# Turning q, k and the FFN's product by DMA instead of by matmuls in a two-layer encoder kernel

## The chip, the cores and the metric

One core of a Trainium2 chip runs the whole program. The metric is device time in microseconds, the median of three runs, beside one profiled execution from which all rows here come. PE is TensorE, DVE VectorE, ACT ScalarE, POOL GpSimd and SP the engine that only issues DMAs.

## The reference, in short

Two layers over 256 tokens of width 1024, all in float32. Each layer computes

```python
h = rms_norm(x); z = h @ w_in            # q,k,v of branches A and B, pool channels, gates
q, k = rope(rms_norm(q)), rope(rms_norm(k))   # per head of 64
ya = attention_A(q, k, v) @ w_a; yb = attention_B(...) @ w_b; yc = pool(u) @ w_c
x = x + (g0*ya + g1*yb + g2*yc) @ w_out
h2 = rms_norm(x)
x = x + (silu(h2 @ w_gate) * (h2 @ w_up)) @ w_down      # inner width 2816
```

Branch A has 8 query heads and 2 key heads, branch B 12 of each.

## The kernel before, in words

The weights come as a stream of 136 units of 1 MiB, 68 for each layer, in a ring of four slots. Each unit is 128 x (4 x 512) float32. ScalarE rounds it to float32r (w_hi, L499), VectorE subtracts to get the rest (w_lo, L643, in place of the raw weights), and TensorE multiplies hi by hi, hi by the low part of the activations (L917, L919) and low by hi (L928), for both halves m = 0, 1 of 128 tokens. That makes 24 matmuls of 512 columns for a unit. A unit t of a layer is a step in the program of every engine: units 0 to 25 are z (13 chunks of 512 columns, two units each), 26 to 30 the branches, 31 to 34 w_out, 35 to 56 the FFN's gate and up (11 chunks f0 to f10, two units each), 57 to 67 w_down. The order of work is written out by hand: in step t ScalarE and VectorE split unit t + 2, and turns_before(t) and turns_within(t) (L118 to L134) say which activations are turned there.

Turning means that [tokens, channels] becomes [channels, tokens], as TensorE needs it. TensorE does it by transposes against an identity matrix (L950) into PSUM banks 6 and 7. For q and k ("qk", nine batches, 17 tiles of 128 channels for two token halves) it reads zqk after VectorE's rotate and norm_rotated, and ScalarE copies the bank to qkT (L518). scores() waits for that. For the FFN ("hidden") VectorE makes the product in hid (L884, L889), TensorE transposes it with four matmuls, ScalarE copies the bank to hT_hi (L514) and VectorE subtracts for hT_lo (L679). Chunk i is turned before unit 38 + 2i. w_down, from unit 57, reads chunks 2q and 2q + 1 in its unit q < 5, and the last chunk in its unit 5.

REGIONS are the six parts of q and k: 8, 2, 4, 8, 8 and 4 heads, with the steps in which each token half is rotated, (2,3), (4,4), (5,5), (6,7), (8,9) and (10,11). rotate(t) starts with the sums of squares; GpSimd makes the norms from them with power() (L433, L435); norm_rotated stands in the next step of VectorE's program and waits for them.

SP loads the stream in a loop of the machine: it waits until unit u - 4 is done, then issues unit u into its slot. Instructions of one engine, SP's waits too, are carried out in order.

Of the kernel before, what the change touches and what calls it, by code (L numbers as in the profile page):

```python
# [18 lines left out]
BF16 = mybir.dt.bfloat16  # L19
ALU = mybir.AluOpType  # L20
# [75 lines left out]
    6: [("qk", 0)], 7: [("qk", 2)], 14: [("qk", 6)],  # L96
# [5 lines left out]
    0: [("mix_x", 2), ("mix_x", 3)], 6: [("qk", 1)],  # L102
    10: [("qk", 3)], 11: [("qk", 4)], 12: [("qk", 5)], 14: [("qk", 7)], 15: [("qk", 8)],
# [34 lines left out]
QK_BATCH = [(0, 2), (2, 2), (4, 1), (5, 2), (7, 2), (9, 2), (11, 2), (13, 2), (15, 2)]  # L138
SCALED = ("mix_x", "mixed", "ffn_x")
SPLIT = ("o", "merged", "hidden")  # L140
PLAIN = ("qk", "probs", "pool")
# [6 lines left out]
def plan_banks():  # L148

    order = {b: [] for b in range(8)}  # L150

    def pair(first, name):
        for m in range(MT):
            order[first + m].append((name, m))

    for c in range(Z_CHUNKS):
        pair(2 if c in (0, 2, 4) else 0, f"z{c}")
    order[2] += [("o", 0), ("o", 2)]
    order[3] += [("o", 1), ("o", 3)]
    for i in range(ATT):  # L160
        order[4 + i % 2].append(("s", i))
    for first, name in ((4, "C0"), (0, "C1"), (4, "A0"), (2, "B0"), (0, "B1"), (4, "A1"), (2, "W0"), (0, "W1")):
        pair(first, name)
    for i in range(FC):
        pair(2 * ((i + 1) % 2), f"f{i}")
    pair(X_BANKS[0], "D0")
    pair(X_BANKS[1], "D1")
    n = 0
    for t in range(UNITS):
        for b in turns_before(t) + turns_within(t):  # L170
            if b[0] != "o":
                order[6 + n % 2].append(b)
                n += 1
    assert n % 2 == 0
    use = {name: (b, k) for b, names in order.items() for k, name in enumerate(names)}
    return order, use, {b: len(names) for b, names in order.items()}
# [33 lines left out]
def build(nc, x, stream, params, b_gate, eye, angles, pooling, mask, out):  # L210
# [3 lines left out]
    with ExitStack() as ctx:  # L214
# [28 lines left out]
        aT_lo = sb("aT_lo", [P, KT, SEQ], F32R)  # L243
        qkT = sb("qkT", [P, QTILES, SEQ])
# [6 lines left out]
        pool_mat = sb("pool_mat", [P, MT, POOL_G, SEQ])  # L251
        mixT_hi = sb("mixT_hi", [P, POOL_G, SEQ], F32R)
# [16 lines left out]
        hT_hi = sb("hT_hi", [P, KF, SEQ], F32R)  # L269
        hT_lo = sb("hT_lo", [P, KF, SEQ], F32R)  # L270
# [45 lines left out]
        sig_done = sem("sig_done")  # L316
        vchain = sem("vchain")
# [58 lines left out]

        block = ctx.enter_context(nc.Block())
# [3 lines left out]
        @block.sync  # L381
        def _(sp):
            def first_piece(k):
                sp.dma_start(w_raw[:, 0, k, :], stream_v[0:P, NC * k:NC * k + NC]).then_inc(piece_landed[k], 16)

            sp.dma_start(x_sb[:, 0, 0:NC], xv[:, 0, 0:NC]).then_inc(x0_loaded[0], 16)
            first_piece(0)
            sp.dma_start(x_sb[:, 1, 0:NC], xv[:, 1, 0:NC]).then_inc(x0_loaded[1], 16)
            for k in range(1, UK):
                first_piece(k)  # L390
            sp.sem_inc(unit_landed[0], 16)
            sp.dma_start(x_sb[:, :, NC:D], xv[:, :, NC:D]).then_inc(x1_loaded, 16)
            for s in range(1, RING):
                sp.dma_start(w_raw[:, s, :, :].rearrange("p k n -> p (k n)"), stream_v[s * P:s * P + P, :]
                             ).then_inc(unit_landed[s], 16)
            with sp.Fori(1, DEPTH * UNITS // RING) as turn:
                for s in range(RING):

                    sp.wait_ge(unit_done, turn * RING + (s + 1))
                    sp.dma_start(w_raw[:, s, :, :].rearrange("p k n -> p (k n)"),  # L400
                                 stream_v[bass.ds((turn * RING + s) * P, P), :]
                                 ).then_inc(unit_landed[s], 16)

            ov = out.rearrange("b (p m) d -> (b p) m d", m=MT)
            for half, first in enumerate(X_BANKS):
                for m in range(MT):
                    sp.wait_ge(bank_free[first + m], DEPTH * USES[first + m] + 1)
                    cols = slice(NC * half, NC * half + NC)
                    sp.dma_start(ov[:, m, cols], x_sb[:, m, cols]).then_inc(out_done, 16)
            sp.wait_ge(out_done, 16 * 2 * MT)  # L410

        @block.gpsimd
        def _(pool):
# [30 lines left out]

            def load_bias(lay, g):
                if g >= 2:
                    for m in range(MT):
                        wait_emptied(pool, lay, (f"z{GATE_CHUNK + g - 2}", m))
                pool.dma_start(bias_sb[:, g % 2, :],
                               gate_v[lay * 6 + g:lay * 6 + g + 1, :].to_broadcast([P, NC])  # L450
                               ).then_inc(bias_loaded[g % 2], 16)

            for lay in range(DEPTH):
# [9 lines left out]
                n = 0  # L463
                for name, _, hs, first, _, _, _ in REGIONS:

                    mul, eps = (1.0, HD * EPS) if name[2] == "q" else (1.0 / HD, EPS)
                    for m in range(MT):
                        pool.wait_ge(head_sums, lay * TURNED + (n + 1))
                        h = slice(first, first + hs)
                        power(lay, 2 + n, (rs[:, m, h], rs_in[:, m, h], neg_half[:, m, h]),  # L470
                              ss[:, m, h], mul, eps, head_norms)
                        n += 1
# [6 lines left out]
                load_params(min(lay + 1, DEPTH - 1))  # L479

        @block.scalar
        def _(act):
# [20 lines left out]
            def turn(lay, name):  # L503
                kind, i = name
                if kind in SCALED:
                    n = SCALED_TURNS.index(name)
                    wait_emptied(act, lay, name)
                    src = scratch[:, NC * (n % 2):NC * (n % 2) + NC]
                    nc.scalar.activation(turn_dest(name, True), turn_view(name, src), ACT.Copy  # L509
                                         ).then_inc(turn_hi, 1)  # L510
                    return
                wait_full(act, lay, name)
# [3 lines left out]
                elif kind == "qk":  # L516
                    first, k = QK_BATCH[i]
                    free(nc.scalar.activation(qkT[:, first:first + k, :].rearrange("p k n -> p (k n)"),  # L518
                                              B(name)[:, 0:k * SEQ], ACT.Copy), name)
                elif kind == "probs":  # L520
                    free(nc.scalar.activation(probsT[:, i % 2, :], B(name)[:, :], ACT.Copy), name)  # L521
                else:
                    free(nc.scalar.activation(pooledT[:, 2 * i:2 * i + 2, :].rearrange("p k n -> p (k n)"),
# [104 lines left out]
        def _(dve):  # L628
# [40 lines left out]
            def low_turn(lay, name):  # L669
# [3 lines left out]
                if name[0] in SCALED:  # L673
# [3 lines left out]
                                            ).then_inc(turn_lo, 1)  # L677
                else:
# [143 lines left out]
            for lay in range(DEPTH):  # L822
# [3 lines left out]
                for t in range(UNITS):  # L826
# [52 lines left out]
                    if 0 <= i < FC and odd:  # L879

                        made = []
                        for m in range(MT):
                            dve.wait_ge(sig_done, lay * 2 * FC + (2 * i + m + 1))
                            made.append(link(nc.vector.scalar_tensor_tensor(  # L884
                                scratch[:, 2 * NC + 256 * m:2 * NC + 256 * m + 256], B((f"f{i}", m))[:, 0:256],
                                rstd[:, 1, m:m + 1], sg[:, i % 2, m, :], ALU.mult, ALU.mult)))
                        for m in range(MT):
# [12 lines left out]
        def _(pe):  # L900
# [41 lines left out]
            def transposes(lay, name):  # L942
                kind, i = name
                if kind == "o":
                    return
# [24 lines left out]
                elif kind == "qk":  # L970
                    first, k = QK_BATCH[i]

                    region = (0, 0, 1, 2, 3, 3, 4, 4, 5)[i]
                    pe.wait_ge(rotated, lay * TURNED + 2 * (region + 1))
                    for j in range(k):
                        for m in range(MT):
                            last = turn(P * (2 * j + m), zqk[:, m, P * (first + j):P * (first + j + 1)])
# [6 lines left out]
                elif kind == "hidden":  # L984
                    for m in range(MT):
                        wait_emptied(pe, lay, (f"f{i}", m))
                    for k in range(2):
                        for m in range(MT):
                            last = turn(P * (2 * k + m), hid[:, i % 2, m, P * k:P * k + P])
# [17 lines left out]
            def scores(lay, p):  # L1007
# [70 lines left out]
            for lay in range(DEPTH):  # L1078
                for t in range(UNITS):
# [36 lines left out]
                    else:  # L1116
                        q = t - U_DOWN
                        if q < 5:
                            for i in (2 * q, 2 * q + 1):
                                wait_emptied(pe, lay, ("hidden", i))  # L1120
                            last = columns(lay, t, "D0", hT, range(UK * q, UK * q + UK), q == 0, False)
                        elif q == 5:
                            wait_emptied(pe, lay, ("hidden", FC - 1))
# [111 lines left out]
```

## Time and profile before

| | us |
|---|---|
| median of 3 runs | 848.45 (848.27 to 849.31) |
| profiled execution | 849.7 |
| its span, first to last instruction | 847.9 |
| TensorE busy with matmuls | 842.3 |
| VectorE busy | 552.7 |
| ScalarE busy | 420.1 |
| GpSimd busy | 69.2 |

Busy is the union of an engine's instruction times. Matmuls are pipelined, so the time of one row is longer than the distance between two. A lead is how long before TensorE's use a split of weights is ready.

### The profile page before, as it was taken

Reading aid. Unit: us, or ns where it says so; the run is one execution under the profiler, and the core shown is the slowest. Engines: PE = TensorE matmul, PEld = TensorE weight load, DVE = VectorE, ACT = ScalarE, POOL = GpSimd, SP = SyncE. Lnnn points to the kernel's source line nnn. Section 1 sums busy time; section 2 is a strip of 40 time slices with the busy share of each in tenths; the row PEclk is TensorE's granted clock in tenths of the full one; section 3 lists DMA queues with packets and bytes.
Section 4 is the critical chain, followed back from the end, with each engine's and each line's share of the span. In section 5 each row is a group of like instructions: output and inputs, shape, how many; then the busy total and the mean of one; then the engine's idle time right before and its main releaser. Section 6 shows DMA issues by size and latency. Waiting matters only on the chain.

```text
span 847.9 us, 10500 instructions
## 1 busy us (share of the span) xinstructions
PE 842.3 (99%) x4100; PEld 689.4 (81%) x4100; DVE 552.7 (65%) x688; ACT 420.1 (50%) x505; POOL 69.2 (8%) x86
## 2 busy tenths in 40 slices
PE   9999999999999999999999999999999999999998
PEld 7888778888888888888888877778888888888886
DVE  5999565657775656654379984565686666656552
ACT  6766544564354444443456665544744544444330
POOL 1333000000030000000024310000000200000000
PEclk9999999999999999999999999999999999999999
DMA  9745334444546555555455543444445555545551
GB/s 351 269 166 192 130 132 174 162 143 157 197 167 226 199 175 175 195 194 187 172 192 199 180 168 106 168 162 148 163 155 194 193 179 192 192 169 186 198 190 59
DMA packets 23116, 151.60 MB, mean 179 GB/s; under 512 B 2816, under 2 KB 2976, under 8 KB 5664
## 3 DMA queue, kind: packets, MB, share of 16 engines
q1 hardware_dynamic: 21152, 144.71, 48.3%
q0 software_dynamic: 1632, 6.18, 2.0%
q8 instruction: 33, 0.54, 0.2%
q10 hardware_dynamic: 288, 0.08, 0.0%
q14 instruction: 11, 0.09, 0.0%
HBM read 149.91 MB, written 1.05 MB: 178 GB/s over the span
## 4 chain that ended last, share of the span: by engine, by line
PE 98%; ACT 1%; DMA 0%; DVE 0%; SPq 0%; issue 0%
PE bank L917 30%; PE bank L919 29%; PE bank L928 29%; PE bank L950 5%; PE bank L1057 2%; PE bank L1033 1%; PE bank L1024 1%; PE bank L997 1%; DMA x_sb<-in_x_dram 0%; PE bank L1003 0%; DVE w_lo L643 0%; PE bank L1067 0%; ACT w_hi L499 0%; ACT zvu L610 0%; ACT aT_hi L509 0%; ACT probsT L521 0%
## 5 line engine op out<-in xcount | busy, mean ns | idle before, releaser
L643 DVE TENSOR_TENSOR w_lo<-w_raw,w_hi 128x2048 fp32r<-128x2048 f32 x134 | 307.0, 2293 | 128.3 <-ACT w_hi L499 128.0
L917 PE MATMUL bank<-w_hi,aT_hi 128*128 128x512 f32 x832 | 333.3, 401 | 0.0
L919 PE MATMUL bank<-w_hi,aT_lo 128*128 128x512 f32 x832 | 325.0, 391 | 0.0
L499 ACT ACTIVATE w_hi<-w_raw 128x2048 fp32r<-128x2048 f32 x134 | 256.1, 1913 | 100.3 <-DMA w_raw<-in_stream_dram 100.1
L928 PE MATMUL bank<-w_lo,aT_hi 128*128 128x512 f32 x832 | 223.7, 391 | 0.1
L917 PEld LDWEIGHTS bank<-w_hi,aT_hi 128*128 128x128 f32 x832 | 156.6, 188 | 36.0 <-issue 5.0
L928 PEld LDWEIGHTS bank<-w_lo,aT_hi 128*128 128x128 f32 x832 | 155.6, 188 | 33.4 <-DVE w_lo L643 0.6
L919 PEld LDWEIGHTS bank<-w_hi,aT_lo 128*128 128x128 f32 x832 | 156.7, 188 | 30.7
L917 PE MATMUL bank<-w_hi,hT_hi 128*128 128x512 f32 x176 | 68.9, 391 | 0.0
L919 PE MATMUL bank<-w_hi,hT_lo 128*128 128x512 f32 x176 | 68.5, 389 | 0.0
L514 ACT ACTIVATE hT_hi<-bank 128x512 fp32r<-128x512 f32 x22 | 13.2, 598 | 78.1 <-PE bank L950 78.1
L624 ACT ACTIVATE sg<-bank,rstd 128x256 f32<-128x256 f32 x44 | 20.9, 475 | 58.4 <-PE bank L928 52.0
L928 PE MATMUL bank<-w_lo,hT_hi 128*128 128x512 f32 x176 | 47.7, 389 | 0.0
L679 DVE TENSOR_TENSOR hT_lo<-bank,hT_hi 128x512 fp32r<-128x512 f32 x22 | 15.2, 692 | 40.8 <-ACT hT_hi L514 40.8
L521 ACT ACTIVATE probsT<-bank 128x512 f32<-128x512 f32 x32 | 17.4, 595 | 43.6 <-PE bank L950 43.6
L928 PEld LDWEIGHTS bank<-w_lo,hT_hi 128*128 128x128 f32 x176 | 33.0, 188 | 6.9
L919 PEld LDWEIGHTS bank<-w_hi,hT_lo 128*128 128x128 f32 x176 | 33.1, 188 | 6.7
L917 PEld LDWEIGHTS bank<-w_hi,hT_hi 128*128 128x128 f32 x176 | 33.0, 188 | 6.7
L884 DVE SCALAR_TENSOR_TENSOR scratch<-bank,rstd,sg 128x256 f32<-128x256 f32 x44 | 21.1, 481 | 21.2 <-ACT sg L624 21.2
L439 POOL TENSOR_TENSOR sx<-ssx 128x2 f32<-128x2 f32 x4 | 4.0, 1010 | 362.4 <-ACT probsT L547 362.4
L435 POOL TENSOR_TENSOR rs<-rs_in,neg_half 128x8 f32<-128x8 f32 (+2 forms) x24 | 33.2, 1381 | 2.0
L816 DVE TENSOR_TENSOR x_sb<-bank,x_sb 128x512 f32<-128x512 f32 x16 | 10.6, 686 | 28.6 <-PE bank L928 28.6
(97 smaller groups left out, 717.6 us busy)
## 6 DMA issues: line engine op xcount, KB each, us to landing
w_raw<-in_stream_dram SPq DMA_DIRECT2D x135, 1024.0 KB, 4.7
bias_sb<-in_b_gate_dram POOLq DMA_DIRECT2D x12, 256.0 KB, 4.5
par<-in_params_dram POOLq DMA_DIRECT2D x3, 384.0 KB, 3.5
w_raw<-in_stream_dram SPq DMA_DIRECT2D x4, 256.0 KB, 4.9
pool_mat<-in_pooling_dram POOLq DMA_DIRECT2D x1, 1024.0 KB, 8.2
out_dram<-x_sb SPq DMA_DIRECT2D x4, 256.0 KB, 4.0
x_sb<-in_x_dram SPq DMA_DIRECT2D x2, 256.0 KB, 4.0
x_sb<-in_x_dram SPq DMA_DIRECT2D x1, 512.0 KB, 6.2
```

The source lines that it names most:

```text
L435: nc.gpsimd.tensor_tensor(dst[0], dst[1], dst[2], ALU.pow).then_inc(signal, 1)
L499: nc.scalar.activation(w_hi[:, j % RING, :, :].rearrange("p k n -> p (k n)"), w_raw[:, j % RING, :, :].rearrange("p k n -> p (k n)"), ACT. ...
L521: free(nc.scalar.activation(probsT[:, i % 2, :], B(name)[:, :], ACT.Copy), name)
L624: nc.scalar.activation(sg[:, i % 2, m, :], B((f"f{i}", m))[:, 0:256], ACT.Sigmoid, scale=rstd[:, 1, m:m + 1]).then_inc(sig_done, 1)
L643: nc.vector.tensor_tensor(w[0], w[1], w[2].bitcast(F32), ALU.subtract).then_inc(unit_lo, 1)
L679: ins = nc.vector.tensor_tensor(turn_dest(name, False), turn_view(name, B(name)[:, :]), hi, ALU.subtract)
L884: made.append(link(nc.vector.scalar_tensor_tensor(scratch[:, 2 * NC + 256 * m:2 * NC + 256 * m + 256], B((f"f{i}", m))[:, 0:256], rstd[:, ...
L917: nc.tensor.matmul(o, src[0][:, k, tok], w_hi[:, slot, wk + i, :], start=first and i == 0, stop=False)
L919: nc.tensor.matmul(o, src[1][:, k, tok], w_hi[:, slot, wk + i, :], start=False, stop=False)
L928: last = nc.tensor.matmul(o, src[0][:, k, tok], w_lo[:, slot, wk + i, :], start=False, stop=final and i == len(tiles) - 1)
L950: return nc.tensor.transpose(b[:, at:at + P], src, ident[:, :])
L1057: last = nc.tensor.matmul(B(("o", o))[HD * r:HD * r + HD, at:at + w], zvu[:, kt, col(r):col(r) + HD], probsT[:, r, c:c + cw], start=(n == ...
```

## The change

Three things change. First, the FFN's product is no longer transposed by TensorE. GpSimd copies the low and the high 16-bit halves of hid into two planes (two copies), one DMA from SP's queue transposes them, and GpSimd writes the halves back into whole words in hT_raw (two copies). ScalarE and VectorE then make hT_hi and hT_lo from SBUF, in a step that is two later than before. Second, q and k go the same way, in 12 parts a layer (six regions, two token halves): a split copy, a transposing DMA, a join copy into qkT. In step t GpSimd does the head norms of the parts rotated in t, the splits of those of t - 1 and the joins of regions of t - 3. Third, SP's loop is written out, 132 steps, with the transposing DMAs between the loads of weights. The turned halves of q and k lie in the room of zqk; the rooms of halves and turned share the place of qkT, and hT_raw that of hT_lo.

```diff
-    i, odd = divmod(t - U_FFN - 3, 2)
+    i, odd = divmod(t - U_FFN - 5, 2)
     if 0 <= i < FC and not odd:
         out.append(("hidden", i))
...
-            with sp.Fori(1, DEPTH * UNITS // RING) as turn:
...
+            def turn_hidden(lay, i):
+                n = lay * FC + i
+                sp.wait_ge(halves_ready, 2 * (n + 1))
+                if i >= 2:
+                    sp.wait_ge(raw_ready, 2 * (n - 1))
+                b = i % 2
+                sp.dma_start_transpose(turned[:, b, :, :, :, :].rearrange("p m h k t -> p (m h k) t"),
+                                       halves[:, b, :, :, :].rearrange("p m h f -> p (m h f)")
+                                       ).then_inc(halves_turned[b], 16)
+            def turn_heads(lay, r, m):
+                sp.wait_ge(heads_split, lay * TURNED + (MT * r + m + 1))
+                sp.dma_start_transpose(turned_room(r, m).rearrange("p (g t) -> p g t", t=P), split_room(r, m)
+                                       ).then_inc(heads_turned[r], 16)
+            for u in range(RING, DEPTH * UNITS):
+                s = u % RING
+                sp.wait_ge(unit_done, u + 1)
+                sp.dma_start(w_raw[:, s, :, :].rearrange("p k n -> p (k n)"), stream_v[u * P:u * P + P, :]
+                             ).then_inc(unit_landed[s], 16)
+                lay, t = divmod(u - RING, UNITS)
+                i, odd = divmod(t - U_FFN - 2, 2)
+                if lay >= 0 and 0 <= i < FC and not odd:
+                    turn_hidden(lay, i)
+                for n in range(TURNED):
+                    if lay >= 0 and REGIONS[n // MT][-1][n % MT] == t - 1:
+                        turn_heads(lay, *divmod(n, MT))
...
+            def split_heads(lay, n):
+                r, m = divmod(n, MT)
+                first, k = HEAD_TILES[r]
+                pool.wait_ge(rotated, lay * TURNED + (n + 1))
+                both = zqk[:, m, P * first:P * (first + k)].bitcast(U16).rearrange("p (f h) -> p h f", h=2)
+                to = split_room(r, m).rearrange("p (h f) -> p h f", h=2)
+                nc.gpsimd.tensor_copy(to, both).then_inc(heads_split, 1)
+            def join_heads(lay, r, m):
+                first, k = HEAD_TILES[r]
+                pool.wait_ge(heads_turned[r], (lay + 1) * 16 * MT)
+                both = qkT[:, first:first + k, P * m:P * m + P].bitcast(U16).rearrange("p k (t h) -> p h k t", h=2)
+                nc.gpsimd.tensor_copy(both, turned_room(r, m).rearrange("p (h k t) -> p h k t", h=2, t=P)
+                                      ).then_inc(heads_joined, 1)
...
+            def hidden_halves(lay, i):
+                b = i % 2
+                for m in range(MT):
+                    wait_emptied(pool, lay, (f"f{i}", m))
+                both = hid[:, b, :, :].bitcast(U16).rearrange("p m (f h) -> p m f h", h=2)
+                for h in range(2):
+                    nc.gpsimd.tensor_copy(halves[:, b, :, h, :], both[:, :, :, h]).then_inc(halves_ready, 1)
+            def hidden_whole(lay, i):
+                b = i % 2
+                uses = (FC + 1 - b) // 2
+                pool.wait_ge(halves_turned[b], 16 * (lay * uses + i // 2 + 1))
+                both = hT_raw[:, 2 * i:2 * i + 2, :].bitcast(U16).rearrange("p k (m t h) -> p k m t h", m=MT, h=2)
+                for h in range(2):
+                    nc.gpsimd.tensor_copy(both[:, :, :, :, h],
+                                          turned[:, b, :, h, :, :].rearrange("p m k t -> p k m t")
+                                          ).then_inc(raw_ready, 1)
...
+                for t in range(U_C0):
+                    (head_norm of the parts of t; split_heads of t - 1; join_heads of regions of t - 3)
...
+                for i in range(FC):
+                    hidden_halves(lay, i)
+                    hidden_whole(lay, i)
...
+                if kind == "hidden":
+                    act.wait_ge(raw_ready, 2 * (lay * FC + i + 1))
+                    nc.scalar.activation(turn_dest(name, True), hT_raw[:, 2 * i:2 * i + 2, :], ACT.Copy
+                                         ).then_inc(turn_hi, 1)
...
+                        if i >= 2:
+                            dve.wait_ge(halves_ready, 2 * (lay * FC + i - 1))
...
                 if p == 0:
-                    wait_emptied(pe, lay, ("qk", 2))
+                    pe.wait_ge(heads_joined, lay * TURNED + 2 * 2)
                 if p == 4:
-                    wait_emptied(pe, lay, ("qk", 7))
-                    wait_emptied(pe, lay, ("qk", 8))
+                    pe.wait_ge(heads_joined, lay * TURNED + TURNED)
```

## Rows read from the trace of the kernel before

**Rows 1.** The page: busy time, share and instructions; the chain by engine.
```profile
PE 842.3 (99%) x4100; PEld 689.4 (81%) x4100; DVE 552.7 (65%) x688; ACT 420.1 (50%) x505; POOL 69.2 (8%) x86
...
PE 98%; ACT 1%; DMA 0%; DVE 0%; SPq 0%; issue 0%
```

**Rows 2.** Groups by line and shape: count, busy us, mean ns, idle before.
```profile
L950 PE MATMUL bank<-ident,hid 128*128 128x128 f32 x88 | 13.2, 272 | 0.0
...
L950 PE MATMUL bank<-ident,zqk 128*128 128x128 f32 x68 | 10.4, 273 | 0.8 <-ACT probsT L521 0.8
...
L518 ACT ACTIVATE qkT<-bank 128x512 f32<-128x512 f32 x16 | 9.6, 600 | 7.5 <-PE bank L950 7.3
```

**Rows 3.** Timeline of TensorE in the FFN: start us, us, instruction.
```profile
256.94 1.08 PE L928 MATMUL bank<-w_lo,aT_hi 128*128 128x512 f32 x4
...
260.14 1.07 PE L928 MATMUL bank<-w_lo,aT_hi 128*128 128x512 f32 x4
...
262.87 1.07 PE L928 MATMUL bank<-w_lo,aT_hi 128*128 128x512 f32 x4
```

**Rows 4.** The same while q and k are turned.
```profile
43.03 1.07 PE L928 MATMUL bank<-w_lo,aT_hi 128*128 128x512 f32 x4
...
46.23 1.08 PE L928 MATMUL bank<-w_lo,aT_hi 128*128 128x512 f32 x4
```

**Rows 5.** Busy us by stretch: its length, engines, granted clock, DMA share, GB/s.
```profile
24.00:85.00 61.00, 61.00 (x287) 50.11 (x286) 58.10 (x103) 38.83 (x54) 20.78 (x24) 1.00 0.56 205
45.00:76.00 31.00, 31.00 (x146) 25.11 (x145) 30.52 (x50) 18.67 (x22) 12.57 (x14) 1.00 0.53 187
76.00:111.00 35.00, 34.61 (x184) 27.01 (x183) 21.23 (x37) 20.40 (x41) 1.55 (x2) 1.00 0.37 135
246.00:405.00 159.00, 159.00 (x725) 131.56 (x725) 93.18 (x86) 68.42 (x63) 6.90 (x7) 1.00 0.55 191
```

**Rows 6.** Timeline of VectorE: splits of weights.
```profile
54.07 2.28 DVE L643 TENSOR_TENSOR w_lo<-w_raw,w_hi 128x2048 fp32r<-128x2048 f32 x1
...
59.59 2.29 DVE L643 TENSOR_TENSOR w_lo<-w_raw,w_hi 128x2048 fp32r<-128x2048 f32 x1
...
83.75 2.29 DVE L643 TENSOR_TENSOR w_lo<-w_raw,w_hi 128x2048 fp32r<-128x2048 f32 x1 [1.75 <-ACT w_hi L499]
```

**Rows 7.** Timeline of TensorE: the first low matmuls of two units.
```profile
68.73 1.07 PE L928 MATMUL bank<-w_lo,aT_hi 128*128 128x512 f32 x4
...
98.39 1.08 PE L928 MATMUL bank<-w_lo,aT_hi 128*128 128x512 f32 x4
```

**Rows 8.** Timeline of GpSimd: the mask's cast, and a small operation.
```profile
21.67 1.03 POOL L460 CAST mask_sb<-gates 128x1024 bf16<-128x1024 f32 x1
...
57.64 0.30 POOL L433 TENSOR_SCALAR rs_in<-ss 128x8 f32<-128x8 f32 x1 [3.44 <-DVE ss L715]
```

**Rows 9.** Timeline in the FFN: a unit's w_hi, and the unit's first matmul.
```profile
270.35 1.91 ACT L499 ACTIVATE w_hi<-w_raw 128x2048 fp32r<-128x2048 f32 x1
...
280.94 0.48 PE L917 MATMUL bank<-w_hi,aT_hi 128*128 128x512 f32 x1
```

**Rows 10.** Timeline of VectorE: a split beside the mask's cast, and one without.
```profile
22.12 2.73 DVE L643 TENSOR_TENSOR w_lo<-w_raw,w_hi 128x2048 fp32r<-128x2048 f32 x1 [1.56 <-ACT w_hi L499]
...
26.67 2.28 DVE L643 TENSOR_TENSOR w_lo<-w_raw,w_hi 128x2048 fp32r<-128x2048 f32 x1
```

**Rows 11.** DMA in the FFN, 281 to 371 us: queue, packets, MB, share; issues.
```profile
q1 hardware_dynamic: 2304, 16.78, 53.0%
...
w_raw<-in_stream_dram SPq DMA_DIRECT2D x16, 1024.0 KB, 4.7
```

**Rows 12.** DMA issues of the page: count, KB each, median us to landing.
```profile
out_dram<-x_sb SPq DMA_DIRECT2D x4, 256.0 KB, 4.0
...
gates<-in_mask_dram POOLq DMA_DIRECT2D x1, 512.0 KB, 8.6
```

**Rows 13.** Waits of SP's queue: us in total, times, longest.
```profile
SPq L400 <- PE bank L928: 732.2, 132, 10.2
```

More of the change, by code:

```diff
@@ L170, in plan_banks @@
         for b in turns_before(t) + turns_within(t):
-            if b[0] != "o":
+            if b[0] not in ("o", "hidden"):
                 order[6 + n % 2].append(b)
                 n += 1
-    assert n % 2 == 0
     use = {name: (b, k) for b, names in order.items() for k, name in enumerate(names)}
@@ L243, in build @@
         aT_lo = sb("aT_lo", [P, KT, SEQ], F32R)
+        with ExitStack() as shared:
+            halves = sb("halves", [P, 2, MT, 2, 256], U16, shared)
+            turned = sb("turned", [P, 2, MT, 2, 2, P], U16, shared)
         qkT = sb("qkT", [P, QTILES, SEQ])
@@ L251, in build @@
         pool_mat = sb("pool_mat", [P, MT, POOL_G, SEQ])
+        with ExitStack() as shared:
+            head_halves = sb("head_halves", [P, MT * QTILES * 2 * P], U16, shared)
         mixT_hi = sb("mixT_hi", [P, POOL_G, SEQ], F32R)
@@ L269, in build @@
         hT_hi = sb("hT_hi", [P, KF, SEQ], F32R)
+        with ExitStack() as shared:
+            hT_raw = sb("hT_raw", [P, KF, SEQ], F32, shared)
         hT_lo = sb("hT_lo", [P, KF, SEQ], F32R)
@@ L316, in build @@
         sig_done = sem("sig_done")
+        halves_ready = sem("halves_ready")
+        halves_turned = [sem(f"halves_turned{b}") for b in range(2)]
+        raw_ready = sem("raw_ready")
+        hidden_ready = sem("hidden_ready")
+        heads_split = sem("heads_split")
+        heads_turned = [sem(f"heads_turned{r}") for r in range(len(REGIONS))]
+        heads_joined = sem("heads_joined")
         vchain = sem("vchain")
@@ L375, in turn_view, with split_room, turned_room @@
             return ap.rearrange("p (k n) -> p k n", k=2)
+        def split_room(r, m):
+            first, k = HEAD_TILES[r]
+            at = 2 * P * (MT * first + m * k)
+            return head_halves[:, at:at + 2 * P * k]
+        def turned_room(r, m):
+            first, k = HEAD_TILES[r]
+            return zqk[:, m, P * first:P * (first + k)].bitcast(U16)
         block = ctx.enter_context(nc.Block())
@@ L462, in _ @@
                                    ).then_inc(pooling_loaded, 16)
[L463 to L472, printed above, removed]
+                for t in range(U_C0):
+                    for n in range(TURNED):
+                        if REGIONS[n // MT][-1][n % MT] == t:
+                            head_norm(lay, n)
+                    for n in range(TURNED):
+                        if REGIONS[n // MT][-1][n % MT] == t - 1:
+                            split_heads(lay, n)
+                    for r, region in enumerate(REGIONS):
+                        if region[-1][1] == t - 3:
+                            for m in range(MT):
+                                join_heads(lay, r, m)
                 for g in range(2, 6):
@@ L943, in transposes @@
                 kind, i = name
-                if kind == "o":
+                if kind in ("o", "hidden"):
                     return
@@ L969, in transposes @@
                         last = turn(P * k, merged[:, m, P * (UK * half + k):P * (UK * half + k + 1)])
[L970 to L977, printed above, removed]
                 elif kind == "probs":
@@ L983, in transposes @@
                         last = turn(P * at, probs[:, i % 2, P * c:P * c + P])
[L984 to L989, printed above, removed]
                 elif kind == "pool":
```

40 lines of the change are left out of this document (23 added, 17 removed).

## The prediction

> **What bounds the kernel now.** I read the page's busy shares and chain first: the matmul row is busy 842.3 us of 847.9, and 98% of the chain that ended last is TensorE [rows 1]. So time is won by taking work from TensorE, and lost where something else arrives later than TensorE wants it. Next came the grouped instructions, for what the removed transposes are [rows 2], then the timeline, for what they cost between matmuls [rows 3, 4]. Then the stages: between 45 and 76 us VectorE is busy 30.52 of 31.00 us, between 76 and 111 us 21.23 of 35, and in the FFN stretch 93.18 of 159 [rows 5]. The first of these is where q and k are rotated, and it is the tight place: the splits of the weights start 5.52 us apart there (54.07, 59.59) [rows 6], the step of a VectorE with no gap, while a unit without transposes takes TensorE 5.44 us (twice the 2.72 between groups of low matmuls in [rows 3]). VectorE lives from its lead. The split that starts at 59.59 and ends at 61.88 is for the unit whose low matmuls start at 68.73: 6.85 us ahead; the one of 83.75 is 12.35 us ahead of 98.39 [rows 6, 7].
>
> The profiled execution took 849.7 us around a span of 847.9; the median shown is 848.45, 1.25 us less. Sums are made against 849.7, and 1.25 is then taken off.
>
> **What goes from TensorE.** 88 transposes of hid and 68 of zqk [rows 2]. In the FFN, groups of low matmuls start 2.72 us apart (260.14, 262.87) and 3.20 apart where four transposes stand between (256.94, 260.14) [rows 3]: 0.48 us for four. Among q and k it is the same, 43.03 to 46.23 [rows 4]. So one costs 0.12 us, not the 0.27 of its own row, since they are pipelined. 88 x 0.12 = 10.6 and 68 x 0.12 = 8.2: 18.8 us off the path. ScalarE also loses 16 copies of 0.6 us and two shorter ones out of PSUM [rows 2]; it is not the bound, and I count nothing.
>
> **What comes to GpSimd.** Per layer 12 splits and 12 joins of q and k: 17 tiles x 2 halves x 128 x 2 token halves = 8704 elements a partition each way, and 4 x 11 copies of 512 elements in the FFN. No row shows a 16-bit copy with a stride. The nearest is the mask's cast, 1024 elements in 1.03 us [rows 8]. Below, a copy costs at least the 0.30 us that GpSimd takes for 8 elements [rows 8]; above, with two passes for each word that is taken apart, I set twice the cast, 2.06. I take 1.03 us for 1024 elements (half of the 24 copies for q and k are smaller), as the row nearest in kind, and keep 2.06 for the range.
>
> In the FFN this is hidden: four copies of 0.5 to 1 us a pair of units (10.9 us), GpSimd otherwise idle (6.9 us busy of 159 [rows 5]), and the products are needed by TensorE five units or more after they are made. The ScalarE and VectorE halves of the turn stand two units later in the program than before, and w_hi of the unit that starts at 280.94 is ready at 272.26, 8.7 us early [rows 9], so a late join of a few us delays nothing.
>
> For q and k it is not. VectorE and GpSimd collide: the split of weights that starts at 22.12, inside the mask's cast (21.67 to 22.70), takes 2.73 us where others take 2.28 [rows 8, 10]. It was held about as long as the cast went on. By the kernel's lines nearly all that VectorE does while q and k are rotated has two operands in SBUF, so I let copies and VectorE share one lane, except for the reductions, some 0.6 of each 5.5 us; about 8 parts in 10 of the copies' time comes on top of VectorE's. The Trainium skill ("SBUF — State Buffer", on the port shared with GpSimd) says that a tensor-tensor operation with both inputs in SBUF and a GpSimd operation that reads SBUF exclude each other, the later one waiting for the end of the first. By that rule all but the reductions collide, and the trace agrees in its one place, 0.45 us; without it the copies would be free for VectorE.
>
> The ledger for one layer, up to the unit that starts near 96: splits up to b_k1's first and joins up to b_q1's come before its weights are split: 8192 + 5632 = 13,824 elements, 13.9 us, of which 8/10 is 11.1. TensorE comes 22 transposes earlier, 2.6 us. Together 13.7 against a lead of 12.35: 1.4 us late. At 66.9, 7168 elements (7.2 us, 5.8 in the way) and 1.2 us of transposes use up the 6.85. So VectorE's lead is just used up. GpSimd itself has the head norms (20.78 us in 24 to 85 [rows 5]), 17.5 us of copies and, for each copy, a wait for the VectorE operation under way (0.5 to 1 us, up to the 2.28 of a weight split): 50 to 62 us in 61. A head norm queued behind a join then comes late, and VectorE's wait before norm_rotated with it, and behind that wait the next weight split. I set this at as much again: 3 us of stall a layer, 6 in all. The bounds are 0 (copies fall into gaps) and what 2.06 us gives (second rival).
>
> **What comes to the DMA queue.** A layer issues 12 transposing DMAs for q and k, six of 256 KB and six smaller, and 11 of 256 KB for the FFN, all on SP's queue among the weights. A MiB of weights occupies the engines 2.98 us (53.0% of 90 us for 16) [rows 11]; so q and k leave 2.46 us a unit, a pair of FFN units 4.9. No row has a transposing DMA. By plain bytes one of 256 KB takes 0.75 us of the engines; from above stand the landing of a plain one of 256 KB, 4.0 us, and the slowest landing of any, 8.6 [rows 12], should nothing overlap. I take 2 us, nearer to bytes because the 4.0 is mostly delay, as 1024 KB land in 4.7 [rows 11]: hidden in both stages. The Trainium skill ("DMA: Bandwidth & Descriptors", on measured facts) gives 261 GB/s for transposes whose rows don't adjoin; an estimate by that page is 1.0 us, by which the DMA rival below would fall away; no trace here tests it.
>
> SP's waits: behind heads_split or halves_ready stand the weights of the next unit. They are issued 5.4 us later, so a GpSimd that is late by less than a unit costs nothing. The written-out loop replaces two-instruction steps that wait for TensorE 732 us in all [rows 13]: nothing.
>
> The other new waits (p = 0 and 4 on heads_joined, pool's copy at unit 16, the products on the halves of two chunks before) end units before they are due, if GpSimd is late by less than one.
>
> **Sum.** 849.7 - 18.8 + 6 = 836.9, and against the median 835.6 us.
>
> **Rivals.**
> *All is hidden.* Copies fall into gaps or are faster than the cast. For it: VectorE was held only 0.45 us by a cast of 1.03. Against it: 30.52 of 31.00 us busy. 849.7 - 18.8 - 1.25 = 829.7.
> *GpSimd becomes the bound while q and k are turned (slower).* One mechanism: the 16-bit copies cost 2.06 us for 1024. The ledger near 96 us: 27.7 x 0.8 + 2.6 - 12.35 = 12.4, and 1.5 for the late norms: 13.9 us a layer, 27.8 in all, so 857.5. It decides from 9.4 us a layer, a copy of 1.6 us. For it: GpSimd's own queue is full even at 1.03, and halves are strided; against it: the cast's one ns an element.
> *Transposing DMAs crowd out weights (slower).* At 4.9 us of the engines each, q and k lack 2.4 us in some seven units, 17 less a lead of some 7.5: 10 a layer, which eats the gain (849); at 8.6 the FFN lacks 3.7 us a pair too, and the sum is near 970. For it: nothing shows such a DMA; against it: plain ones leave room.
> *The change doesn't do what it says:* no transposes stay in the program, so only stalls could return the 18.8 us.
>
> **Chances.** Stall of a few us 0.38 (own range 831 to 843), all hidden 0.27, GpSimd the bound 0.19, DMAs 0.12, a balance near no change 0.04. A measurement tells 0.2% (1.7 us) from no change. Faster: the first two, 0.65; same 0.04; slower 0.31. The range leaves out the far DMA case and the fringes of the others: 828 to 866.
>
> **What would show it.** Right: no L950 rows of hid and zqk, matmul groups in the FFN 2.72 apart throughout, w_lo's lead near zero between 60 and 100 us and again a layer later, TensorE idle there for a few us behind w_lo, VectorE's w_lo rows above 2.3 us. Wrong: gaps in the FFN (weights late, SP's queue waiting for halves), copies of 1024 well over 1.03 us, transposes landing later than 6 us, or no gap at all in the first stage.

## The result, and the profile after

The changed kernel takes 857.52 us, median of 4 runs (856.62 to 858.06), beside 848.69 (848.27 to 849.31) for the kernel before on the same chip: a ratio of 1.0096, 95% interval 1.0081 to 1.0112. The forecast was 835.6 and faster, so it had the wrong sign, though the time lies within its wide range of 828 to 866. The span grew by 8.2 us, 847.9 to 856.1.

The page of the changed kernel: busy time and instructions, the chain by engine, the granted clock in 40 slices, and the DMA packets.
```profile
PE 827.7 (97%) x3944; PEld 677.6 (79%) x3944; DVE 583.8 (68%) x688; ACT 413.4 (48%) x487; POOL 251.3 (29%) x222
...
PEclk9999799999999999999999979999999999999999
...
DMA packets 64526, 161.83 MB, mean 189 GB/s; under 512 B 44224, under 2 KB 44384, under 8 KB 47072
...
PE 80%; DVE 11%; issue 5%; ACT 1%; DMA 1%; POOL 1%; SPq 0%; DVEq 0%; ACTq 0%
```
Beside [rows 1]: TensorE has 14.6 us less work in a span that is 8.2 us longer, VectorE's 688 instructions take 31.1 us more, and VectorE has 11% of the chain. Two slices show the clock below full speed, one a layer.

The next fence has the stretches of the changed kernel, with the columns of [rows 5]: length, busy us and count of PE, PEld, DVE, ACT and POOL, granted clock, DMA share, GB/s.
```profile
24.00:85.00 61.00, 54.15 (x242) 44.05 (x240) 60.24 (x90) 31.20 (x41) 49.26 (x41) 0.97 0.63 205
...
55.00:76.00 21.00, 21.00 (x97) 16.93 (x96) 20.79 (x22) 9.45 (x14) 20.66 (x15) 1.00 0.58 188
76.00:111.00 35.00, 23.87 (x107) 18.80 (x106) 24.10 (x37) 17.06 (x29) 18.34 (x17) 0.80 0.55 174
246.00:405.00 159.00, 159.00 (x710) 131.68 (x708) 105.66 (x97) 76.06 (x74) 58.65 (x51) 1.00 0.67 215
```
And the kernel before between 55 and 76 us:
```profile
55.00:76.00 21.00, 21.00 (x99) 16.91 (x98) 20.73 (x30) 11.91 (x14) 7.54 (x8) 1.00 0.50 176
```
The busy time of VectorE is the same in both, 20.7 and 20.8 us; the count says what happened: 30 instructions before, 22 after. It was full already, and each one now lasts longer. TensorE pays later, between 76 and 111 us, where it works 23.87 of 35 us (34.61 before). The FFN has no gap.

I also timed the stages, each from the first matmul of its first unit to that of the next stage, the last to the end of the span. All figures are us, before and then after, for the two layers:

| units | layer 1 | layer 2 |
|---|---|---|
| 2 to 11 (q, k rotated; the probabilities of pair 0 transposed at the end) | 58.67, 68.57 | 58.91, 69.14 |
| 12 | 8.19, 9.80 | 8.19, 8.91 |
| 13 to 34 | 151.50, 149.51 | 151.50, 149.50 |
| 35 to 56 (gate, up) | 125.51, 120.70 | 125.51, 120.67 |
| 57 to 67 (w_down) | 61.21, 60.73 | 64.59, 64.35 |

The FFN gives back 10.4 us, units 13 to 34 give 4.0, and units 2 to 12 cost 22.5: in all 8.1 more, which is the growth of the span.

The timeline of the changed kernel around the loss: POOL, then DVE, then PE (start us, us, instruction, idle before it and its releaser).
```profile
65.32 2.37 POOL L509 COPY head_halves<-zqk 128x1024 uint16<-128x1024 uint16 x1
...
83.16 1.04 POOL L509 COPY head_halves<-zqk 128x1024 uint16<-128x1024 uint16 x1
84.14 4.59 POOL L516 COPY qkT<-zqk 128x1024 uint16<-128x1024 uint16 x2
...
64.52 2.28 DVE L744 TENSOR_TENSOR w_lo<-w_raw,w_hi 128x2048 fp32r<-128x2048 f32 x1
66.72 1.52 DVE L851 TENSOR_TENSOR zqk<-zqk,rs 128x512 f32<-128x512 f32 x1
...
83.08 1.28 DVE L857 TENSOR_REDUCE neg_max<-bank 128x2 f32<-128x512 f32 x2
84.28 3.27 DVE L744 TENSOR_TENSOR w_lo<-w_raw,w_hi 128x2048 fp32r<-128x2048 f32 x1
...
87.66 1.47 DVE L880 TENSOR_SCALAR probs<-probs,rden 128x256 f32<-128x256 f32 x2
...
89.24 0.62 DVE L880 TENSOR_SCALAR probs<-probs,rden 128x256 f32<-128x256 f32 x2
...
67.63 1.07 PE L1036 MATMUL bank<-w_lo,aT_hi 128*128 128x512 f32 x4
...
89.28 1.94 PE L1058 MATMUL bank<-ident,probs 128*128 128x128 f32 x8 [11.13 <-DVE probs L880]
```
The same three steps of the kernel before:
```profile
75.09 1.28 DVE L753 TENSOR_REDUCE neg_max<-bank 128x2 f32<-128x512 f32 x2
...
78.68 0.62 DVE L776 TENSOR_SCALAR probs<-probs,rden 128x256 f32<-128x256 f32 x2
...
79.41 0.61 DVE L776 TENSOR_SCALAR probs<-probs,rden 128x256 f32<-128x256 f32 x2
...
80.06 1.03 PE L950 MATMUL bank<-ident,probs 128*128 128x128 f32 x8
```
The row maxima of the first head pair's softmax came at 75.09 and now at 83.08, 8.0 us late. The weight split between them and the probabilities is itself held beside the joins (3.27 for 2.28), as are the probabilities (1.47 for 0.62). TensorE begins to transpose the probabilities at 89.28 in place of 80.06, 9.2 late, and since it comes to them sooner it stands still for 11.13 us. The probabilities of a pair come in two batches, and TensorE waits for each by itself. Before, the first was ready at 79.30 and TensorE took it at 80.06; the second was ready at 80.02 for transposes that began at 80.49: leads of 0.8 and 0.5 us. In layer 2 they were ready at 496.83 and 497.55 and taken at 497.05 and 497.70, so there was next to no lead. Counted from unit 2's first matmul, TensorE there begins 9.7 us late (67.6 us for 57.9). The split ready at 66.80 is used at 67.63, a lead of 0.83 us where it had been 6.85 [rows 6, 7]: nearly gone, but in time.

Waits in the changed kernel: us in total, times, longest.
```profile
SPq L436 <- POOL head_halves L509: 85.4, 18, 7.7
SPq L430 <- POOL halves L534: 7.2, 12, 1.6
...
POOL hT_raw L543 <- DMA turned<-halves: 134.5, 22, 8.0
...
PE bank L1058 <- DVE probs L880: 22.8, 2, 11.7
```
Two waits of TensorE, one a layer, make 22.8 us. Grouped instructions of the changed kernel: count, busy us, mean ns, idle before.
```profile
L534 POOL COPY halves<-hid 128x512 uint16<-128x512 uint16 x44 | 74.1, 1711 | 4.5 <-DVE hid L997 4.5
L543 POOL COPY hT_raw<-turned 128x512 uint16<-128x512 uint16 x44 | 33.8, 815 | 134.5 <-DMA turned<-halves 134.5
L509 POOL COPY head_halves<-zqk 128x1024 uint16<-128x1024 uint16 x12 | 29.8, 2482 | 0.0
...
L516 POOL COPY qkT<-zqk 128x1024 uint16<-128x1024 uint16 x12 | 20.0, 1712 | 0.0
L851 DVE TENSOR_TENSOR zqk<-zqk,rs 128x512 f32<-128x512 f32 x12 | 15.8, 1313 | 0.0
```
A split copy has a mean of 2.48 us, but 1.04 at 83.16, where VectorE reads only PSUM (neg_max, 83.08). The product zqk x rs is 0.684 us before and 1.313 now. So each of the two is longer beside the other than by itself.

### The profile page after: what moved, and what is told of

The parts are those of the page before. It is cut to its first block, busy times and chain, and to the rows that moved or that the text cites. A ratio compares the mean times of both kernels' runs of the same rounds, so it can differ in the third digit from the quotient of the medians.

```text
span 856.1 us, 9943 instructions
## 1 busy us (share of the span) xinstructions
PE 827.7 (97%) x3944; PEld 677.6 (79%) x3944; DVE 583.8 (68%) x688; ACT 413.4 (48%) x487; POOL 251.3 (29%) x222
## 4 chain that ended last, share of the span: by engine, by line
PE 80%; DVE 11%; issue 5%; ACT 1%; DMA 1%; POOL 1%; SPq 0%; DVEq 0%; ACTq 0%
PE bank L1025 24%; PE bank L1027 24%; PE bank L1036 24%; PE bank L1058 3%; DVE zqk L851 2%; DVE scratch L834 2%; PE bank L1150 2%; DVE w_lo L744 1%; DVE zqk L838 1%; DMA w_raw<-in_stream_dram 1%; DVE ss L819 1%; DVE zqk L843 1%; PE bank L1126 1%; PE bank L1091 1%; PE bank L1117 1%
## 5 line engine op out<-in xcount | busy, mean ns | idle before, releaser
L744 DVE TENSOR_TENSOR w_lo<-w_raw,w_hi 128x2048 fp32r<-128x2048 f32 x134 | 313.1, 2338 | 128.6 <-ACT w_hi L597 128.2
L534 POOL COPY halves<-hid 128x512 uint16<-128x512 uint16 x44 | 74.1, 1711 | 4.5 <-DVE hid L997 4.5
L543 POOL COPY hT_raw<-turned 128x512 uint16<-128x512 uint16 x44 | 33.8, 815 | 134.5 <-DMA turned<-halves 134.5
L725 ACT ACTIVATE sg<-bank,rstd 128x256 f32<-128x256 f32 x44 | 20.8, 473 | 74.7 <-PE bank L1036 68.2
L509 POOL COPY head_halves<-zqk 128x1024 uint16<-128x1024 uint16 (+2 forms) x24 | 44.9, 1878 | 7.1 <-DVE zqk L851 7.1
L523 POOL DMA_DIRECT2D bias_sb<-in_b_gate_dram x12 | 6.7, 557 | 121.8 <-DVE gates L971 121.8
L1058 PE MATMUL bank<-ident,probs 128*128 128x128 f32 x128 | 18.4, 291 | 22.8 <-DVE probs L880 22.8
```

The lines of the kernel that those rows point to most:

```text
L509: nc.gpsimd.tensor_copy(to, both).then_inc(heads_split, 1)
L534: nc.gpsimd.tensor_copy(halves[:, b, :, h, :], both[:, :, :, h]).then_inc(halves_ready, 1)
L543: nc.gpsimd.tensor_copy(both[:, :, :, :, h], turned[:, b, :, h, :, :].rearrange("p m k t -> p k m t")).then_inc(raw_ready, 1)
L725: nc.scalar.activation(sg[:, i % 2, m, :], B((f"f{i}", m))[:, 0:256], ACT.Sigmoid, scale=rstd[:, 1, m:m + 1]).then_inc(sig_done, 1)
L744: nc.vector.tensor_tensor(w[0], w[1], w[2].bitcast(F32), ALU.subtract).then_inc(unit_lo, 1)
L1058: return nc.tensor.transpose(b[:, at:at + P], src, ident[:, :])
```

## The experiments

Ratios are to the kernel before, timed beside each run (medians 848.71 to 848.92).

| run | median us (range) | ratio, 95% interval |
|---|---|---|
| e1, FFN part alone | 838.11 (837.96 to 838.85) | 0.9869 (0.9851 to 0.9887) |
| e2, q and k part alone | 867.63 (867.27 to 869.42) | 1.0221 (1.0199 to 1.0242) |
| e3, no transposing DMAs for q, k | 856.63 (856.44 to 857.04) | 1.0084 (1.0066 to 1.0102) |
| e4, q, k copies write only | 837.98 (837.50 to 838.36) | 0.9866 (0.9848 to 0.9884) |
| e5, pair 0's softmax a step earlier | 850.89 (850.55 to 852.48) | 1.0032 (1.0021 to 1.0043) |
| e6, branch B's copies late | 847.07 (845.77 to 849.03) | 0.9984 (0.9975 to 0.9994) |
| e7, A by TensorE, B late by DMA | 836.84 (835.50 to 837.67) | 0.9858 (0.9843 to 0.9873) |
| e8, e7 and softmax earlier | 835.66 (835.39 to 836.42) | 0.9850 (0.9836 to 0.9863) |
| e9, filler matmuls in the wait | 852.92 (852.58 to 853.57) | 1.0047 (1.0032 to 1.0063) |
| e10, joins on ScalarE | 848.17 (846.74 to 849.29) | 0.9992 (0.9982 to 1.0001) |
| e11, e7 and joins on ScalarE | 833.36 (833.14 to 834.74) | 0.9815 (0.9802 to 0.9829) |
| e12, e11 and softmax earlier | 834.75 (834.24 to 836.06) | 0.9836 (0.9822 to 0.9849) |

**One part at a time.** e1 puts the q and k batches back on TensorE and ScalarE and drops their copies and DMAs; e2 does the same with the FFN's product.
```diff
 # e1
+    6: [("qk", 0)], 7: [("qk", 2)], 14: [("qk", 6)],
...
+    10: [("qk", 3)], 11: [("qk", 4)], 12: [("qk", 5)], 14: [("qk", 7)], 15: [("qk", 8)],
...
-                    turn_heads(...); split_heads(...); join_heads(...)
 # e2
-    i, odd = divmod(t - U_FFN - 5, 2)
+    i, odd = divmod(t - U_FFN - 3, 2)
...
-                    turn_hidden(...); hidden_halves(...); hidden_whole(...)
```


> Only the FFN's product is turned by DMA; q and k are turned by TensorE as before. Port theory (the loss is all in the stage of q and k, where GpSimd's copies and VectorE's two-operand operations exclude each other): the FFN gives its 88 transposes back, 849 - 10.6 = 838 us, TensorE's clock 1.00 throughout. Rival, each part costs something (split copies of 1.7 us and transposes that land after 5.8 us also hurt the FFN): above 842.

> Only q and k are turned by DMA; the FFN's product is turned by TensorE as before. Port theory: 857.5 + 10.6 = 868 us, with the two idle stretches of TensorE of 11 us and the clock at half for 13.65 us behind each. Rival: if the two parts hurt each other, less than 862.

Against 848.7 us e1 gains 10.6 and e2 loses 18.9; together 8.3 of the 8.8 lost by the whole change. The two parts hardly touch each other, and all of the loss comes with q and k.

**Which resource.** e3 takes the DMAs of q and k away, so that these stay unturned; e4 keeps the DMAs, and GpSimd's 24 split and join copies a layer become as many writes of zeros, which read nothing from SBUF.
```diff
 # e3
-                    turn_heads(lay, *divmod(n, MT))
-                pool.wait_ge(heads_turned[r], (lay + 1) * 16 * MT)
+                pool.wait_ge(heads_split, lay * TURNED + MT * r + MT)
...
-                nc.gpsimd.tensor_copy(both, turned_room(r, m)...).then_inc(heads_joined, 1)
+                nc.gpsimd.tensor_copy(both, split_room(r, m)...).then_inc(heads_joined, 1)
 # e4
-                nc.gpsimd.tensor_copy(to, both).then_inc(heads_split, 1)
+                nc.gpsimd.memset(to, 0).then_inc(heads_split, 1)
-                nc.gpsimd.tensor_copy(both, turned_room(r, m)...).then_inc(heads_joined, 1)
+                nc.gpsimd.memset(both, 0).then_inc(heads_joined, 1)
```


> The changed kernel without the transposing DMAs of q and k: the joins read the split halves where they are, so q and k stay unturned; all copies of GpSimd and their sizes stay. Port theory: no change, 856 to 859 us. DMA theory (the 24 transposes on SP's queue and its waits for the splits, 85 us in all, make weights or joins late): faster by 8 us or more.

> The changed kernel with memsets in place of the split and join copies of q and k (same destinations, zeros, so q and k are zero in the scores); the transposing DMAs stay. GpSimd writes and no longer reads SBUF there. Port theory, reads alone collide: VectorE's product with rs is back from 1.31 to 0.68 us and w_lo to 2.29, the stalls go, 829 to 832 us. Queue theory (GpSimd's own time for 24 instructions and the norms behind them): with memsets about as long as the copies, still above 850.

e3 stays at 856.63: TensorE still waits 11.79 and 11.72 us. So the DMAs, SP's queue and its 85.4 us of waits for split copies are not the cause of the loss. e4 falls to 837.98. Its groups (columns as above):
```profile
L516 POOL MEMSET qkT<- 128x1024 uint16 x12 | 14.5, 1256 | 0.0
...
L509 POOL MEMSET head_halves<- 128x1024 uint16 x12 | 11.4, 946 | 0.0
...
L850 DVE TENSOR_TENSOR zqk<-zqk,rs 128x512 f32<-128x512 f32 x12 | 8.2, 684 | 0.0
```
A write takes GpSimd about as long as a copy without company (0.95 us for the 1.04 of the split; 1.26 for the 1.3 of a join, two of which take 2.57 at 96.92 in the changed kernel, with VectorE idle), and VectorE is back at 684 ns. So it isn't GpSimd's own time for these 24 instructions or an order of semaphores, but GpSimd's reads of SBUF. The Trainium skill ("SBUF — State Buffer", on the shared GpSimd and Vector port) says that a vector operation with two SBUF inputs is shut out only by a GpSimd operation that reads SBUF, the later one blocked until the first is through. By that rule e4 frees VectorE though GpSimd still writes, and e3 does not; both runs agree. The scaling of the probabilities reads only one tensor and one column, and was held too (1.47 for 0.62); no run takes that case by itself.

e4 still missed its 829 to 832 by 6 us. Its stage of units 2 to 11 takes 59.06 and 60.34 us, not less than the 58.67 and 58.91 before, though 18 transposes a layer are gone from it, and TensorE waits 2.1 us for the probabilities in layer 1 (timeline of e4, TensorE) and 3.1 in layer 2:
```profile
80.27 1.36 PE L1057 MATMUL bank<-ident,probs 128*128 128x128 f32 x8 [2.10 <-DVE probs L879]
```
So even with no collision the transposes taken out ahead of the softmax gain nothing: VectorE's chain sets that time, and TensorE only comes early. A smaller part is the weights' arrival: in that stage VectorE stands idle for 0.57 us in layer 1 and 1.07 in layer 2 before a weight split, for a w_hi that ScalarE makes late because its weights had just landed (e4's timelines), waits that the kernel before hasn't. The transposing DMAs on the same queue may be behind them; no run shows it. After the wait in layer 2 the clock is at its lower level for 3.4 us as well.

**Who waits.** If the backlog is worth its 8 to 10 us only because the first softmax has no lead, then moving that softmax in VectorE's and ScalarE's programs ahead of part of the work should give time back (e5), and so should moving the copies behind it (e6).
```diff
 # e5: ScalarE's and VectorE's programs
-                    p = pair_at(t, 0)
+                    p = softmax_at(t)        # pair 0 at PAIR_UNIT - 1
 # e6: SP's and GpSimd's programs
+SPLIT_AT = (3, 4, 5, 5, 12, 12, 12, 12, 13, 13, 13, 13)
+JOIN_AT = (6, 7, 14, 14, 15, 15)
```


> The changed kernel with one difference: the softmax of the first pair of heads (row_max and norm_probs on VectorE, exp on ScalarE) stands one step earlier in the program, ahead of weight splits and of the rotation of b_k1's first half; copies and DMAs are all kept. Theory, first late is the softmax chain behind VectorE's backlog: the wait of 11 us before the transposes of probs falls to 4 to 5 us in each layer and the time to 838 to 845 us. Rival, the weight splits (w_lo, whose lead was 0.8 us) are as late themselves: TensorE then waits for w_lo, and the time stays above 852.

> The changed kernel with the splits, transposes and joins of branch B's q and k moved out of the tight stage: splits in steps 12 and 13, joins in 14 and 15 (scores need them in unit 19); only branch A's copies (5120 elements a partition of them, about 5 us) stay before the first softmax. Port theory: VectorE's backlog at the first softmax falls from 8 us to about 4, TensorE's wait from 11 to 5 or 6, 840 to 847 us. If the loss came from the number of copies wherever they stand: 855 or more.

e5 gives 6.6 us of the 8.8 back, less than expected. The wait in front of pair 0 went to 5.0 us as expected, but a second one appeared, at pair 1's probabilities (waits of e5):
```profile
PE bank L1063 <- DVE probs L885: 15.6, 4, 5.0
```
What of the backlog isn't paid at pair 0 is paid at the next consumer: 2.5 us at pair 1 in layer 1 and 3.1 in layer 2. e6 gives back 10.5 us and still waits 6.0 and 5.9 us. Branch A's copies are left ahead of the softmax, 5 tiles x 256 x 2 = 2560 elements each way; 5.1 us by the forecast's price, of which 8 parts in 10 are 4.1, and TensorE's early arrival, 2.1 to 3.1 us in e4, comes on top: 6.2 to 7.2 us by this estimate, a little above the 6.0 and 5.9. At 847.07 it just reaches the 840 to 847 expected.

**The clock.** In the changed kernel TensorE's granted clock is at its lower level (1.2 of 2.4 GHz) from 81.7 to 95.3 us and from 501.5 to 515.2: it fell while TensorE stood still (78.2 to 89.3 in layer 1) and rose again when it had worked for 6 us. e9 fills the wait with 90 small matmuls into the bank that the probabilities will overwrite.
```diff
+                    if i == 0:
+                        for _ in range(90):
+                            nc.tensor.matmul(b[0:MT * HEADS, 0:MT * HEADS], neg_half..., neg_half..., start=True, stop=True)
```


> The changed kernel, and TensorE does 90 small matmuls of no use (about 0.11 us each, some 10 us) where it otherwise idles before the first pair's probs. If the clock's fall to half behind the idle stretch costs what the rows of the changed kernel suggest (about 3 us a layer: probs' transposes 1.94 for 1.03 us, the first weights' matmuls 3.56 for 1.9), 857.5 - 5 = 851 to 853 us with a clock of 1.00. If the clock costs nothing: 857 or, with some filler too much, 858.

The clock then stays at 1.00 throughout, and 4.6 us come back, some 2.3 a layer; the rest of the loss is the wait. Where the clock differs, from the first transpose of the probabilities to unit 13, the two traces are 2.5 us apart in layer 1 (11.39 and 8.93) and 1.6 in layer 2 (10.50 and 8.91).

**Better versions.** e7 leaves branch A's five tiles, which the first softmax needs, to TensorE, and turns B's twelve by DMA behind it; e10 does the changed kernel's joins of q and k on ScalarE; e8, e11 and e12 combine them.
```diff
 # e7
+    6: [("qk", 0)], 7: [("qk", 2)],         # and ("qk", 1): A by TensorE
+SPLIT_AT = (None, None, None, None, 12, 12, 12, 12, 13, 13, 13, 13)
+JOIN_AT = (None, None, 14, 14, 15, 15)
 # e10, e11
-                nc.gpsimd.tensor_copy(both, turned_room(r, m)...).then_inc(heads_joined, 1)
+                nc.scalar.activation(both, turned_room(r, m)..., ACT.Copy).then_inc(heads_joined, 1)
 # e8 (e7), e12 (e11)
+                    p = softmax_at(t)
```


> Branch A's q and k (10 transposes a layer) are turned by TensorE again, branch B's by DMA in steps 12 to 15, the FFN's product by DMA. Nothing of GpSimd's is added before the first softmax, and no gap there. Port theory: the FFN-only kernel's 838.1 less the 16 transposes a layer that stood behind the first softmax, 32 x 0.12 = 3.8: 834.3 us; the 8 a layer that stood before it gain nothing, because VectorE's norm_probs already ended just as TensorE wanted it. If these count too: 832.4. If copies hurt also in steps 12 to 15: 838 or more.

> As the kernel before it in this list, and the first pair's softmax one step earlier as well. If the softmax chain is what hides the 8 transposes that stood before it: up to 1 us a layer faster than that kernel, 832.4 to 834.3 us. Rival: VectorE now waits about 3 us for the scores at the start of step 10, which costs more than it gives: slower than it by 1 us or more.

> The changed kernel with the joins of q and k on ScalarE at the same steps; splits stay on GpSimd. Port theory: half of the reads that collide with VectorE are gone, the wait before the first probs falls from 11 us to 6 or 7 and the time to 844 to 850 us. Rival, ScalarE is in order and waits for the transposing DMA ahead of its weight splits: w_hi late, 857 or more.

> Branch A's q and k by TensorE, branch B's and the FFN's product by DMA, branch B's joins on ScalarE (the kernel e7_a_pe_b_late with that one change; there four joins held norm_probs in the first layer, a gap of 1.5 us). Port theory: 1 to 2 us faster than e7_a_pe_b_late, 834 to 835.5 us, the stretch of units 13 to 34 at 150.1 us or less in both layers.

> As e11, and the first pair's softmax one step earlier. Port theory: 1 us or so faster than e11 and 1 to 2 us than e8, 833 to 834.5 us.

e7's median is 1.3 us below e1's, but the two intervals overlap, and it misses the 834.3 expected by 2.5. Its units 2 to 11 take as long as e1's (59.04 and 58.93 us for 59.08 and 58.92), as the expectation had it; the miss is in units 13 to 34, 151.53 and 150.10 us where e11 has 149.52. What is left of the collision is in e7's timeline, GpSimd, VectorE, TensorE:
```profile
102.71 6.16 POOL L521 COPY qkT<-zqk 128x1024 uint16<-128x1024 uint16 x4 [6.16 <-DMA zqk<-head_halves]
...
102.88 3.27 DVE L753 TENSOR_TENSOR w_lo<-w_raw,w_hi 128x2048 fp32r<-128x2048 f32 x1 [0.90 <-ACT w_hi L602]
...
106.26 1.99 DVE L889 TENSOR_SCALAR probs<-probs,rden 128x256 f32<-128x256 f32 x2
...
108.39 0.63 PE L1067 MATMUL bank<-ident,probs 128*128 128x128 f32 x4 [1.06 <-DVE probs L889]
```
Four joins in a row hold a weight split and then another pair's probabilities. e10 takes the joins away from GpSimd: the wait of TensorE falls from 11.1 and 11.7 to 7.5 and 7.4 us, a little more being left than expected, and the time by 9.4, to that of the kernel before. Of what is left, 2.1 to 3.1 us are TensorE's early arrival as in e4, and the splits on GpSimd keep the rest. In e11 both changes meet, and it has the lowest median, 833.36 us, 0.6 below what was expected. Its groups:
```profile
L629 ACT ACTIVATE qkT<-zqk 128x1024 uint16<-128x1024 uint16 x8 | 10.3, 1359 | 0.0
...
L860 DVE TENSOR_TENSOR zqk<-zqk,rs 128x512 f32<-128x512 f32 x12 | 8.2, 684 | 0.0
```
And ScalarE's joins beside a weight split, in the timeline of e11:
```profile
97.20 3.81 ACT L629 ACTIVATE qkT<-zqk 128x512 uint16<-128x512 uint16 x4
...
97.35 2.29 DVE L753 TENSOR_TENSOR w_lo<-w_raw,w_hi 128x2048 fp32r<-128x2048 f32 x1 [4.14 <-ACT w_hi L590]
```
The split takes 2.29 us there, for 3.27 beside GpSimd's joins in e7. The products are at 684 ns, and the longest wait of TensorE for probabilities is 0.7 us. An earlier softmax adds nothing to it: e12 was expected to be 1 us faster and isn't. Its units 2 to 11 take 57.70 us in both layers (58.16 and 58.93 in e11), but units 13 to 34 take 151.36 (149.52), where waits of 1.0 us and less return at pair 1. e8 adds the same to e7, and its interval overlaps e7's; at 835.66 it misses the 832.4 to 834.3 expected.

## Why the prediction was wrong

- *FFN.* Forecast 10.6 us off the path, measured 10.4 by stages and 10.6 by e1. Right, and so is what was to hide the rest: groups of low matmuls start 2.72 apart (266.61, 269.33, 272.05), no gap. The split copies there have a mean of 1.71 us for 512 elements, over three times the half microsecond taken and above its upper end of 1.03; GpSimd works 58.65 of 159 us, where 6.9 and four copies of up to 1 us a pair gave at most 51. It was covered all the same.
- *Transposes of q and k.* 8.2 us of work did leave TensorE, but only the 16 a layer from unit 12 on could shorten the kernel: 4.0 us in units 13 to 34, with two waits of 0.39 us that went along with them [rows 2], and about 0.5 a layer in unit 12, hidden there by the slower clock (8.19 us before, 7.74 and 7.72 in e9). The other 18 a layer, 2.2 us by the same 0.12, stood ahead of a point whose time VectorE sets; e4 shows it. TensorE only got there sooner: of its wait of 11.1 us in layer 1, 9.2 are the probabilities' lateness and 1.9 its own early arrival. The ledger rightly set that arrival against the lead.
- *The copies' price.* 1.03 us was taken for 1024 elements, and 1.04 was measured without company. The 8 parts in 10 in the way were about right as well: the ledger had 5.8 us at 66.9 and 11.1 near 96, and the backlog at the softmax, between the two, was 8.0. Beside VectorE the copies themselves took 2.48 us (splits) and 1.71 (joins). The weight splits, where the delay was looked for, were hardly held (mean 2.34 us, 2.29 before); the short products of the rotation were. The port was read rightly from 0.45 us of one row [rows 8, 10].
- *The step that failed* is "VectorE's lead is just used up ... 3 us of stall a layer". The backlog was set against the lead of one consumer, the low matmuls behind the weight splits, 6.85 and 12.35 us. That lead was used up as said, to 0.83 us, and no wait for w_lo came of it. But row_max and norm_probs of pair 0 stand in the same program of VectorE, behind the same backlog, and their user had a lead of 0.5 to 0.8 us in layer 1 and next to none in layer 2. So the backlog counted almost from its first microsecond: in place of 3 us a layer TensorE stood still for 11.1 and 11.7. I had VectorE's rows of that stretch before me and never set them against TensorE's first use of the probabilities.
- *The clock* was in no term. With the measured sizes the forecast's own sum closes: -18.8 for the transposes, -0.8 for the two waits that went with them, +22.8 of stall in place of 6, and +4.6 for the clock make +7.8, for a span that grew by 8.2.
- *Rival 2* gave 857.5, the measured time, by a cause that isn't there (a copy of 2.06 us by itself, where 1.04 was measured). It has the right stage, but it too sets the backlog against the 12.35 us of lead of the weight splits and not against the softmax; the size agrees by chance. *The DMA rival* falls: 22 transposing DMAs of the FFN land in a median of 5.8 us, those of q and k in 2.7, and e3 shows that the latter don't make the loss. Queue q1 of the changed kernel between 290 and 380 us (packets, MB, share of the engines):
```profile
q1 hardware_dynamic: 10820, 19.43, 69.1%
```
Against 53.0% [rows 11] that is 14.5 us more of the engines. Half a unit more of weights is in it (17.34 MB for 16.78, 50.6 us for 47.6); the 256-byte packets of eight transposing DMAs took 10.6 us, 1.3 each, below the 2 taken. So they leave room in the FFN, which has no gap. *All is hidden* holds in the FFN alone.

## What to carry to other kernels

Before loading an engine that is full, list all consumers of its program in order, not only the one that feeds the main loop, and take the smallest lead: here it was 0.8 us and less beside 6.85. Work taken from the engine on the path gains only in stages where that engine is the one that sets the pace. And where the operations of two engines hold each other up, as GpSimd's copies and VectorE's products did here, a price measured alone is a lower end for both; move the copy to an engine that doesn't collide (ScalarE in e11), or behind the chain that is tight.

## What was unexpected of the hardware

- An engine that is full shows no more busy time when it is held, only fewer instructions: 20.73 us for 30 against 20.79 for 22.
- A copy of 512 16-bit elements took 0.6 to 2.8 us in the FFN, mean 1.71, beside 1.04 for 1024 alone: GpSimd is held up as well, also where VectorE is busy only two thirds of the time.
- ScalarE makes a join of 1024 strided 16-bit elements in 1.37 us, beside a mean of 1.71 for GpSimd's.
- After a wait of 11 us TensorE's clock was at 1.2 GHz for 13.6 us, of which part lay in the wait itself; the cost was some 2.3 us a wait (e9).
